# Half of the weight transfers issued by ScalarE instead of SyncE, in an eight-core transformer layer kernel

## The chip, the cores and the metric

The kernel runs on the 8 cores of one Trainium2 chip. Each core computes 32 of the 256 output rows by itself; nothing passes between cores. The metric is the device time in microseconds of the slowest core, the median of three runs.

## The reference

One layer on x of shape (1, 256, 2048), with a memory of 256 rows, all in float32:

```
z = rmsnorm(x) @ w_in                          # 2048 x 5120
u, v = gelu(z[:2048]);  q, k, vd = rest        # gating MLP and differential attention, 8 heads each
h = x + concat(u * (w_s @ norm(v)), diff_attention(q, k, vd)) @ w_out
kv = rmsnorm(mem) @ w_ckv                      # keys k and values v, 2048 x 4096
h = h + softmax(norm(norm(h) @ w_cq) @ norm(k).T) @ v @ w_co
qp = rmsnorm(h) @ peer_wq                      # 8 heads; per half the top 16 of 128 keys, then 16 pairs
h = h + sum over the 16 chosen experts of gate * gelu(norm(h) . U[i]) * V[i]      # per head
```

A core reads all weights (about 142 MB in 512 KB pieces), because every weight meets its 32 own rows, and keys and values are needed for all 256. Then it gathers 32 pairs of rows of U and V for each of its 128 partitions (32 tokens by four groups), 67 MB.

## The kernel before

**Units.** All projections are cut into blocks of 512 output columns, and a block into 8 units (`UNITS`), each with 256 of the 2048 input rows: one transfer of 128 partitions by 4 KB, 512 KB, into one slot of a ring. Blocks are named by a letter and a number: k, q, d, v, u are parts of `w_in` (k: keys, d: attention values, v and u: gating), c is the keys of `w_ckv` and y its values side, o is `w_out`, x is `w_cq`, w is `w_co`, p is `peer_wq`. `SEGMENTS` and the loop of lines 59 to 65 write the order of the 272 units by hand: the segment "k1 q0 q1" gives q0 unit 0, k1 unit 0, q0 unit 1, q0 unit 2, k1 unit 1, and so on. The order is k0; k1 with q0 and q1; d0 with v0 and v1; d1 with u0; u1; c0; c1 with o0 and o1; c2 with o2 and o3; c3 with x0 and x1; x2; x3; y0 to y3; w0 to w3; p0; p1; a pause; p2; p3. `AT[b, r]` is the place of unit r of block b in this order.

**Transfers.** `STREAM` is the list of the 284 transfers in the same order: the 272 weight units, 8 parts of x (256 KB each, one ahead of each unit of k0) and 4 parts of mem (512 KB, ahead of units 0, 2, 4 and 6 of c0). Transfer i goes into slot i % 18 of `raw` (`RAW` = 18). SyncE issues all of them in order: for i of 18 and more it waits until what lay in the slot is used up (semaphore `used`, which TensorE raises once per unit; for parts of x and mem `lo_done`), then issues, and the landing raises `raw_in` of the slot. SyncE also issues memr (2 MB), the keys (1 MB), small tensors and the output. GpSimd issues the gathers on a queue of its own. Numbers that are needed below: transfers 94 to 99 are m2 of mem, c0 unit 4, c0 unit 5, m3 of mem, c0 unit 6, c0 unit 7; transfer 100 is o0 unit 0. Transfers 95, 97 and 99 go into the slots of d1 unit 6, d1 unit 7 and u1 unit 1.

**Two kinds of units.** Units of k, d, c and v are multiplied in split form: ScalarE copies a slot to `w_hi` (line 421, a ring of `NH` = 4), VectorE makes `w_lo` as the rest (line 589) in the slot itself, and TensorE runs three matmuls per piece (lines 918 to 920): 12 per unit of k, d and c, and 6 per unit of v. All others are 2 matmuls a unit straight from the slot (line 928). ScalarE and VectorE work up to `LEAD` = 3 split units ahead: at unit g, ScalarE makes `w_hi` of the third split unit behind it, and for that waits until the transfer has landed and TensorE has used the split unit four places earlier in the ring. Parts of x and mem are split too (lines 430 and 594).

**Walk.** Every compute engine walks `each_unit`: at each place of the order `stream` (the work on the unit), then `side` (attention, norms, turns, at places counted from the end of a block), and at a block's last unit `end`, where ScalarE waits for TensorE's last matmul of the block and copies the result out (lines 445 and 457). Each engine runs its own list strictly in order.

**Tail.** After p1 the first 16 experts are picked by VectorE (the pause), then GpSimd starts the gathers, while p2 and p3 come in. After p3 the rest are picked. The gathers go through a ring of 10 slots.

Of the kernel before, what the change touches and what calls it, by code (L numbers as in the profile page):

```python
# [25 lines left out]
TOK = 256  # L26
# [3 lines left out]
UNITS = KC // PAIR  # L30
# [11 lines left out]
RAW = 18  # L42
# [17 lines left out]
for _s in SEGMENTS:  # L60
    _first, *_others = _s.split()
    _own = [(b, r) for b in _others for r in range(UNITS)]
    for _r in range(UNITS):
        _around = _own[len(_others) * _r:len(_others) * (_r + 1)]
        STEPS += [*_around[:1], (_first, _r), *_around[1:]] if _s != "pause" else [None]
SCHEDULE = [unit for unit in STEPS if unit]
AT = {unit: g for g, unit in enumerate(SCHEDULE)}
# [5 lines left out]
SOURCE = {"u": ("w_in", 0), "v": ("w_in", 2), "q": ("w_in", 4), "k": ("w_in", 6), "d": ("w_in", 8),  # L73
          "c": ("w_ckv", 0), "y": ("w_ckv", 4), "o": ("w_out", 0), "x": ("w_cq", 0), "w": ("w_co", 0), "p": ("peer_wq", 0)}
# [11 lines left out]
PART = {"x": 2, "m": 4}  # L86
STREAM = []
# [14 lines left out]
NTH_SPLIT = {key: n for n, key in enumerate(SPLITS)}  # L102
# [32 lines left out]
def hybrid_layer(nc, x_parts, mem_parts, x_own, mem, small, onehot, rel_bias, w_in, w_ckv, w_out, w_cq, w_co, peer_wq,  # L135
                 keys, peer_u, peer_v, out):
    sources = {"w_in": w_in, "w_ckv": w_ckv, "w_out": w_out, "w_cq": w_cq, "w_co": w_co, "peer_wq": peer_wq}
    ctx = ExitStack()
    with ctx:
        def sb(name, shape, dt=F32):  # L140
            return ctx.enter_context(nc.sbuf_tensor(name, shape, dt))

        def sem(name):
            return ctx.enter_context(nc.semaphore(name))
# [16 lines left out]
        raw = sb("raw", [P, RAW, PAIR * NB])  # L161
# [62 lines left out]
        raw_in = [sem(f"raw_in{s}") for s in range(RAW)]  # L224
        hi_done, lo_done, used, evac = sem("hi_done"), sem("lo_done"), sem("used"), sem("evac")
# [5 lines left out]
        x_squared, x_sums, own_sums = sem("x_squared"), sem("x_sums"), sem("own_sums")  # L231
# [44 lines left out]
        def split_ahead(name, r):  # L276

            g = AT[name, r]
            n = min(BY_STEP[g] + LEAD, HN_UNITS if g <= LAST_HN else len(SPLIT_UNITS))
            return NTH_SPLIT[("w", *SPLIT_UNITS[n - 1])]  # L280
# [11 lines left out]
        GELUS = {(b, r + 1): n for (b, r), n in DOTS.items()}  # L292
        turn_of = {g: i for i, g in enumerate(gathers)}

        block = ctx.enter_context(nc.Block())

        @block.sync
        def _(sp):
            sp.dma_start(smalls[:, 0:KC], small[:, 0:KC]).then_inc(gain_in, 16)
            for i, (kind, b, r) in enumerate(STREAM):  # L300
                if i >= RAW:
                    before, b0, r0 = STREAM[i - RAW]
                    if before == "w":
                        sp.wait_ge(used, AT[b0, r0] + 1)
                    else:
                        sp.wait_ge(lo_done, NTH_SPLIT[before, b0, r0] + 1)
                    if before == "x":
                        sp.wait_ge(x_squared, r0 + 1)
                if kind == "w":
                    name, first = SOURCE[b[0]]  # L310
                    src = sources[name][(first + int(b[1])) * UNITS + r]
                else:
                    src = (x_parts if kind == "x" else mem_parts)[r]
                dst = raw[:, i % RAW, 0:PART["x"] * TOK] if kind == "x" else raw[:, i % RAW]
                sp.dma_start(dst, src).then_inc(raw_in[i % RAW], 16)
                if (kind, b, r) == ("w", "k0", 1):
                    sp.dma_start(smalls[:, KC:], small[:, KC:]).then_inc(small_in, 16)
                if (kind, b, r) == ("w", "k0", 3):
                    sp.dma_start(h[:], x_own).then_inc(own_in, 16)
                if (kind, b, r) == ("w", "d1", 0):  # L320
                    sp.dma_start(memr[:], mem).then_inc(mem_in, 16)
                if (kind, b, r) == ("w", "w0", 7):
                    sp.wait_ge(x_ctx, CROSS_H)
                    sp.dma_start(keysT, keys).then_inc(keys_in, 16)
            sp.wait_ge(res_out, 1)
            sp.dma_start(out, res).then_inc(finished, 16)
            sp.wait_ge(finished, 16)
# [80 lines left out]
        def _(act):  # L408
# [3 lines left out]
            def hi_up_to(last):  # L412
                while nxt[0] <= last:
                    kind, b, r = SPLITS[nxt[0]]
                    i = STREAM.index((kind, b, r))
                    act.wait_ge(raw_in[i % RAW], 16 * (i // RAW + 1))
                    if kind == "w":
                        n = NTH_UNIT[b, r]
                        if n >= NH:
                            act.wait_ge(used, AT[SPLIT_UNITS[n - NH]] + 1)  # L420
                        act.activation(w_hi[:, n % NH], raw[:, i % RAW], ACT.Copy).then_inc(hi_done, 1)  # L421
                    else:
                        if nxt[0] == 0:
                            act.wait_ge(gain_in, 16)
                        if kind == "m" and r == 0:
                            act.wait_ge(used, LAST_HN + 1)
                        gain = G_MIX if kind == "x" else G_MEM
                        for c in range(PART[kind]):
                            k = PART[kind] * r + c
                            ins = act.activation(hn_hi[:, k], raw[:, i % RAW, c * TOK:(c + 1) * TOK], ACT.Copy, scale=smalls[:, gain + k:gain + k + 1])  # L430
                        ins.then_inc(hi_done, 1)
                    nxt[0] += 1

            def stream(name, r):
                hi_up_to(split_ahead(name, r))

            def copy_out(name):

                kind, b = name[0], int(name[1])
                bank = BANK[name]  # L440
                act.wait_ge(used, AT[name, UNITS - 1] + 1)
                if name in TURN:
                    if TURN[name] >= 2:
                        act.wait_ge(turned, TURN[name] - 1)
                    act.activation(y[:, TURN[name] % 2], ps[bank][:], ACT.Copy).then_inc(evac, 1)  # L445
                elif kind == "v":
                    act.activation(v[:, b * NB:(b + 1) * NB], ps[bank][:], ACT.Gelu, scale=rsx[:, 0:1]).then_inc(evac, 1)
                else:
                    dst, rs = {"k": (kd, rsx), "d": (vd, rsx), "c": (None, rsm)}[kind]
                    if name == "c0":  # L450
                        act.wait_ge(mem_norm, 1)
                        act.wait_ge(k_turned, 2)
                    if name == "d0":
                        act.wait_ge(toep_out, 16)
                    for m in range(2):
                        to = k_m[:, b % 2, m] if kind == "c" else dst[:, m, b * NB:(b + 1) * NB]
                        ins = act.activation(to, ps[bank + m][:], ACT.Copy, scale=rs[:, m:m + 1])
                    ins.then_inc(evac, 1)
# [112 lines left out]

            hi_up_to(NTH_SPLIT["w", "k0", LEAD - 1])
            each_unit(stream, end, side)
            for n in range(EARLY, PICKS):
                gelu(n)
# [586 lines left out]
```

## Time and profile before

| | us |
|---|---|
| three runs | 688.51, 688.26, 690.32 |
| median | 688.51 |
| profiled execution, its own time | 688.99 |
| its span, slowest core (core 2) | 687.1 |
| spans of the cores | 682.9 to 687.1 |

| engine | busy us | share of the span |
|---|---|---|
| PE (TensorE matmul) | 497.2 | 72% |
| DVE (VectorE) | 284.3 | 41% |
| ACT (ScalarE) | 178.3 | 26% |
| POOL (GpSimd) | 120.9 | 18% |

The span starts with the first instruction of the core. Shares of a whole span are averages over stages of different kinds; the strip of 40 slices and the tables by stretch below are to be read for each stage. "DMA share" is the mean busy share of the core's 16 DMA engines, and GB/s is what they moved. "SPq" is SyncE as issuer of transfers.

### The profile page before, as it was taken

The numbers are of one execution on the slowest core, as the hardware profiler recorded it, in microseconds if no ns is written. First come the engines' busy times: TensorE is split into PE (matmuls) and PEld (weight loads), VectorE is DVE, ScalarE is ACT, GpSimd is POOL, SyncE is SP. The second block draws the span as 40 slices with busy tenths as digits, with TensorE's granted clock in tenths as the row PEclk, the third lists the DMA queues.
The fourth block names the chain that finished last, engine by engine and source line by source line (L and its number), as shares of the span: only waits on it lengthen the run. The fifth ranks groups of instructions, "written<-read, shape, count | busy, mean of one in ns | idle before, by whom it ended". The sixth has DMA issues, their size and how long they took to land.

```text
span 687.1 us, 6557 instructions; the slowest of 8 cores (682.9 to 687.1 us)
## 1 busy us (share of the span) xinstructions
PE 497.2 (72%) x2512; PEld 267.5 (39%) x2512; DVE 284.3 (41%) x440; ACT 178.3 (26%) x282; POOL 120.9 (18%) x134
## 2 busy tenths in 40 slices
PE   3699999999999998999999586774254333333333
PEld 3466688666666665654654121130130000000000
DVE  4962696642853433323210000123558433333433
ACT  4532566843653332214221000121001000000000
POOL 6912200100000010000000000004333623232300
PEclk9999999999999999999999979998566555555555
DMA  7999999999899999999999999999999999999994
GB/s 238 329 317 302 314 326 331 313 340 292 268 331 310 335 329 316 337 322 316 338 327 318 340 320 324 337 312 336 332 337 320 339 336 335 338 336 331 337 337 155
DMA packets 51359, 219.05 MB, mean 319 GB/s; under 512 B 5997, under 2 KB 6005, under 8 KB 42880
## 3 DMA queue, kind: packets, MB, share of 16 engines
q1 hardware_dynamic: 41760, 150.94, 67.7%
q0 software_dynamic: 9568, 67.69, 29.6%
q8 instruction: 20, 0.33, 0.2%
q14 instruction: 11, 0.09, 0.0%
HBM read 218.34 MB, written 0.27 MB: 318 GB/s over the span
## 4 chain that ended last, share of the span: by engine, by line
PE 42%; DMA 39%; DVE 10%; issue 3%; ACT 3%; POOL 2%; SPq 0%; POOLq 0%; DVEq 0%; ACTq 0%
DMA place<-in_peer_v,index 11%; PE ps L928 10%; PE ps L918 9%; DMA place<-in_peer_u,index 8%; PE ps L919 7%; PE ps L920 7%; DMA raw<-in_w_co 6%; DMA raw<-in_peer_wq 6%; DMA vd<-in_peer_u,index 4%; DVE w_lo L589 3%; PE ps L1065 2%; DMA raw<-in_w_ckv 2%; PE ps L948 2%; DMA raw<-in_x_parts 1%; DVE hn_lo L594 1%
## 5 line engine op out<-in xcount | busy, mean ns | idle before, releaser
L589 DVE TENSOR_TENSOR w_lo<-raw,w_hi 128x1024 fp32r<-128x1024 f32 x80 | 104.6, 1317 | 98.9 <-ACT w_hi L421 98.5
L918 PE MATMUL ps<-w_hi,hn_hi 128*128 128x512 f32 x288 | 121.0, 420 | 20.7 <-DVE w_lo L589 17.4
L919 PE MATMUL ps<-w_lo,hn_hi 128*128 128x512 f32 x288 | 114.3, 397 | 0.0
L920 PE MATMUL ps<-w_hi,hn_lo 128*128 128x512 f32 x288 | 114.1, 396 | 0.0
L421 ACT ACTIVATE w_hi<-raw 128x1024 fp32r<-128x1024 f32 x80 | 84.0, 1057 | 109.3 <-PE ps L920 44.9
L928 PE MATMUL ps<-raw,hg 128*32 128x512 f32 x384 | 79.2, 635 | 8.0 <-DMA raw<-in_peer_wq 8.0
L918 PEld LDWEIGHTS ps<-w_hi,hn_hi 128*128 128x128 f32 x288 | 55.1, 191 | 65.6 <-issue 26.8
L928 PE MATMUL ps<-raw,stat 128*32 128x512 f32 x256 | 53.8, 646 | 15.4 <-DMA raw<-in_w_co 14.4
L920 PEld LDWEIGHTS ps<-w_hi,hn_lo 128*128 128x128 f32 x288 | 55.2, 192 | 12.7
L919 PEld LDWEIGHTS ps<-w_lo,hn_hi 128*128 128x128 f32 x288 | 55.4, 192 | 10.0
L1098 PE MATMUL ps<-place,picked 128*32 128x512 f32 x104 | 24.3, 1021 | 44.8 <-DMA place<-in_peer_v,index 44.8
L567 ACT ACTIVATE act_u<-act_u 128x1 f32<-128x1 f32 x32 | 6.5, 203 | 188.7 <-DVE act_u L707 188.7
L387 POOL TENSOR_TENSOR sqo<-h 128x128 f32<-128x128 f32 x8 | 3.6, 456 | 292.5 <-DVE h L653 292.5
L707 DVE CUSTOM_DVE_ANT_0 place<-place,memr 128x2048 f32<-128x2048 f32 x15 | 34.4, 2291 | 47.3 <-DMA place<-in_peer_u,index 47.3
L948 PE MATMUL ps<-four,y 128*128 128x32 f32 x192 | 27.5, 290 | 27.2 <-ACT y L445 27.2
L445 ACT ACTIVATE y<-ps 128x512 f32<-128x512 f32 x24 | 14.3, 595 | 116.4 <-PE ps L928 116.4
L948 PEld LDWEIGHTS ps<-four,y 128*128 128x128 f32 x192 | 26.2, 208 | 42.2 <-issue 41.6
L1098 PE MATMUL ps<-second,picked 128*32 128x512 f32 x72 | 16.6, 1007 | 35.3 <-DMA second<-in_peer_v,index 31.1
L594 DVE SCALAR_TENSOR_TENSOR hn_lo<-raw,smalls,hn_hi 128x256 fp32r<-128x256 f32 x32 | 23.3, 778 | 18.8 <-ACT hn_hi L430 18.7
L1098 PEld LDWEIGHTS ps<-place,picked 128*32 128x32 f32 x104 | 3.1, 138 | 65.0 <-issue 41.0
L928 PEld LDWEIGHTS ps<-raw,hg 128*32 128x32 f32 x384 | 13.1, 112 | 39.0 <-issue 19.5
L404 POOL DMA_INDIRECT place<-in_peer_u,index x15 | 18.2, 1215 | 54.7 <-DVE index L693 33.5
(210 smaller groups left out, 478.4 us busy)
## 6 DMA issues: line engine op xcount, KB each, us to landing
raw<-in_w_in SPq DMA_DIRECT2D x80, 512.0 KB, 18.5
raw<-in_w_ckv SPq DMA_DIRECT2D x64, 512.0 KB, 12.8
raw<-in_w_out SPq DMA_DIRECT2D x32, 512.0 KB, 10.0
raw<-in_w_cq SPq DMA_DIRECT2D x32, 512.0 KB, 14.0
raw<-in_w_co SPq DMA_DIRECT2D x32, 512.0 KB, 19.8
raw<-in_peer_wq SPq DMA_DIRECT2D x32, 512.0 KB, 19.5
raw<-in_x_parts SPq DMA_DIRECT2D x8, 256.0 KB, 10.7
memr<-in_mem SPq DMA_DIRECT2D x1, 2048.0 KB, 25.1
```

What stands on the lines that cost most here:

```text
L404: pool.indirect_dma_start(out=slots[i % SLOTS], out_offset=None, in_=peer_u if kind == "u" else peer_v, in_offset=bass.IndirectOffsetOnAxi ...
L421: act.activation(w_hi[:, n % NH], raw[:, i % RAW], ACT.Copy).then_inc(hi_done, 1)
L445: act.activation(y[:, TURN[name] % 2], ps[bank][:], ACT.Copy).then_inc(evac, 1)
L589: TT(w_lo[:, i % RAW], raw[:, i % RAW], w_hi[:, NTH_UNIT[b, r] % NH].bitcast(F32), ALU.subtract).then_inc(lo_done, 1)
L594: ins = STT(hn_lo[:, k], raw[:, i % RAW, c * TOK:(c + 1) * TOK], smalls[:, gain + k:gain + k + 1], hn_hi[:, k].bitcast(F32), ALU.mult, ALU ...
L707: dve.tensor_tensor_reduce(row, row, x4, 1.0, 0.0, ALU.mult, ALU.add, act_u[:, n:n + 1]).then_inc(dotted, 1)
L918: pe.matmul(o, sh, wh, start=(k == 0), stop=False)
L919: pe.matmul(o, sh, wl, start=False, stop=False)
L920: ins = pe.matmul(o, sl, wh, start=False, stop=(k == KC - 1))
L928: ins = pe.matmul(ps[bank][q], s, raw[:, i % RAW, kk * NB:(kk + 1) * NB], start=(k < 4), stop=(k >= KC - 4))
L948: ins = pe.matmul(ps[4][:, c * OWN:(c + 1) * OWN], y[:, a % 2, c * P:(c + 1) * P], four[:], start=True, stop=True)
L1098: ins = pe.matmul(ps[0][OWN * s:OWN * (s + 1)], picked[:, n % 4], slots[i % SLOTS][:, s * NB:(s + 1) * NB], start=False, stop=(n == PICKS ...
```

## The change

A function `fetch(eng, i)` holds the waits and the issue of transfer i, for either engine. SyncE issues the first 18 transfers and every even one behind them. The odd ones, 133 of the 266 behind the first 18, are issued by ScalarE on its own hardware queue. Each stands in ScalarE's list at the unit that is three places (`BEHIND`) after the unit whose slot it refills, behind the splitting work of that place and ahead of the side work, with the same waits as before. What is transferred, and into which slot, is unchanged.

```diff
+        def fetch(eng, i):
+            kind, b, r = STREAM[i]
+            if i >= RAW:
+                before, b0, r0 = STREAM[i - RAW]
+                if before == "w":
+                    eng.wait_ge(used, AT[b0, r0] + 1)
+                else:
+                    eng.wait_ge(lo_done, NTH_SPLIT[before, b0, r0] + 1)
+                if before == "x":
+                    eng.wait_ge(x_squared, r0 + 1)
...
+            eng.dma_start(dst, src).then_inc(raw_in[i % RAW], 16)
+
+        BEHIND = 3
+        BY_ACT = {g: [] for g in range(len(SCHEDULE))}
+        for i in range(RAW, len(STREAM)):
+            if i % 2:
+                _kind, _b, _r = STREAM[i - RAW]
+                BY_ACT[AT[_b, _r] + BEHIND].append(i)
...
             for i, (kind, b, r) in enumerate(STREAM):
-                if i >= RAW:
...
-                sp.dma_start(dst, src).then_inc(raw_in[i % RAW], 16)
+                if i < RAW or i % 2 == 0:
+                    fetch(sp, i)
...
             def stream(name, r):
                 hi_up_to(split_ahead(name, r))
+                for i in BY_ACT[AT[name, r]]:
+                    fetch(act, i)
```

## Rows read from the trace of the kernel before

**Rows 1.** The page's strip of 40 equal slices, 17.2 us each: tenths busy, and GB/s.
```profile
PE   3699999999999998999999586774254333333333
DMA  7999999999899999999999999999999999999994
GB/s 238 329 317 302 314 326 331 313 340 292 268 331 310 335 329 316 337 322 316 338 327 318 340 320 324 337 312 336 332 337 320 339 336 335 338 336 331 337 337 155
```

**Rows 2.** The page's DMA queues: packets, MB, share of the 16 engines' span.
```profile
q1 hardware_dynamic: 41760, 150.94, 67.7%
q0 software_dynamic: 9568, 67.69, 29.6%
```

**Rows 3.** The page's chain of work that ended last, by engine.
```profile
PE 42%; DMA 39%; DVE 10%; issue 3%; ACT 3%; POOL 2%; SPq 0%; POOLq 0%; DVEq 0%; ACTq 0%
```

**Rows 4.** Stretches: us, then PE, PEld, DVE, ACT, POOL busy us; clock, DMA share, GB/s.
```profile
75.00:131.00 56.00, 55.37 (x261) 44.71 (x260) 45.27 (x49) 36.82 (x49) 4.73 (x2) 1.00 1.00 324
131.00:166.00 35.00, 35.00 (x154) 21.46 (x155) 12.02 (x13) 15.57 (x24) 1.90 (x1) 1.00 0.97 328
166.00:176.00 10.00, 9.99 (x72) 5.85 (x70) 7.20 (x13) 7.88 (x15) 0.00 (x0) 1.00 0.88 246
176.00:190.00 14.00, 14.00 (x69) 11.03 (x63) 10.89 (x17) 10.40 (x16) 0.00 (x0) 1.00 0.96 284
190.00:370.00 180.00, 174.84 (x1016) 108.15 (x1014) 58.00 (x104) 55.44 (x81) 4.64 (x9) 0.99 1.00 325
372.00:470.00 98.00, 72.89 (x330) 20.19 (x326) 14.40 (x53) 11.24 (x19) 3.75 (x9) 0.93 1.00 327
484.00:500.00 16.00, 3.76 (x17) 1.99 (x17) 9.48 (x12) 1.50 (x6) 6.02 (x5) 0.50 0.98 338
540.00:670.00 130.00, 44.17 (x184) 5.07 (x176) 50.21 (x61) 4.05 (x20) 38.50 (x39) 0.50 0.99 336
```

**Rows 5.** SyncE in order of time, 158.5 to 174: start us, us, what.
```profile
158.97 0.33 SPq L315 DMA_DIRECT2D raw<-in_mem_parts  x1
161.91 1.32 SPq L315 DMA_DIRECT2D raw<-in_w_ckv  x2
165.84 0.33 SPq L315 DMA_DIRECT2D raw<-in_mem_parts  x1
166.84 2.32 SPq L315 DMA_DIRECT2D raw<-in_w_ckv  x2
173.50 0.33 SPq L315 DMA_DIRECT2D raw<-in_w_out  x1
```

**Rows 6.** Issues at 162.9 us: duration ns, and time to landing.
```profile
L315 SPq DMA_DIRECT2D raw<-in_w_ckv x1: 328/328/328, 162.9 to 162.9; - x1
DMA to landing us min/median/max: 7.1/7.1/7.1
```

**Rows 7.** ScalarE in order of time, 162 to 174: start us, us, what, idle before.
```profile
162.91 0.60 ACT L445 ACTIVATE y<-ps 128x512 f32<-128x512 f32 x1 [13.44 <-PE ps L928]
165.85 1.27 ACT L457 ACTIVATE vd<-ps,rsx 128x512 f32<-128x512 f32 x2 [2.34 <-PE ps L920]
...
172.09 1.05 ACT L421 ACTIVATE w_hi<-raw 128x1024 fp32r<-128x1024 f32 x1
```

**Rows 8.** The page's DMA issues: KB each, us to landing.
```profile
out<-raw SPq DMA_DIRECT2D x1, 256.0 KB, 2.0
```

**Rows 9.** Issues from 75 to 131 us: duration ns, and time to landing.
```profile
L315 SPq DMA_DIRECT2D raw<-in_w_in x28: 327/752/3942, 74.6 to 129.4; - x28
DMA to landing us min/median/max: 15.9/19.2/25.9
```

**Rows 10.** Copies to w_hi from 75 to 131 us, and ScalarE's wait there: us, times, longest.
```profile
L421 ACT ACTIVATE w_hi<-raw x26: 1040/1060/1071, 75.2 to 130.6; 128x1024 fp32r<-128x1024 f32 x26
ACT w_hi L421 <- PE ps L920: 15.7, 13, 3.8
```

**Rows 11.** Issues from 460 us on: duration ns, and time to landing.
```profile
L315 SPq DMA_DIRECT2D raw<-in_peer_wq x3: 1041/1435/1625, 459.6 to 462.4; - x3
DMA to landing us min/median/max: 22.4/26.3/29.2
```

**Rows 12.** GpSimd's first gather issue: start us, us, what, idle before.
```profile
471.25 1.05 POOL L404 DMA_INDIRECT place<-in_peer_u,index  x1 [33.47 <-DVE index L693]
```

More of the change, by code:

```diff
@@ L293, in hybrid_layer @@
         turn_of = {g: i for i, g in enumerate(gathers)}
+        def fetch(eng, i):
[8 more added lines that the diff above has]
+                    eng.wait_ge(x_squared, r0 + 1)
+            if kind == "w":
+                name, first = SOURCE[b[0]]
+                src = sources[name][(first + int(b[1])) * UNITS + r]
+            else:
+                src = (x_parts if kind == "x" else mem_parts)[r]
+            dst = raw[:, i % RAW, 0:PART["x"] * TOK] if kind == "x" else raw[:, i % RAW]
+            eng.dma_start(dst, src).then_inc(raw_in[i % RAW], 16)
[5 more added lines that the diff above has]
+                BY_ACT[AT[_b, _r] + BEHIND].append(i)
         block = ctx.enter_context(nc.Block())
@@ L300, in _ @@
             for i, (kind, b, r) in enumerate(STREAM):
-                if i >= RAW:
[L302 to L314, printed above, removed]
-                sp.dma_start(dst, src).then_inc(raw_in[i % RAW], 16)
+                if i < RAW or i % 2 == 0:
+                    fetch(sp, i)
                 if (kind, b, r) == ("w", "k0", 1):
```

## The prediction

> **What bounds the kernel now.** I read the strip of slices first. The DMA engines are at nine tenths or more in every slice but the first, the eleventh and the last, at 300 to 340 GB/s, while TensorE is full in the first half only [rows 1]. The table by stretch says the same more finely: share 1.00 from 75 to 131, from 190 to 370 and from 372 to 470 us, and 0.99 in the gathers [rows 4]. So the kernel is bound by the bytes: 150.94 MB of stream and 67.69 MB of gathers [rows 2] through engines that hardly rest. The chain of waits names TensorE for 42% and DMA for 39% [rows 3], but where TensorE is named, the DMA engines are full as well. The one hole is between 131 and 190 us. There the idle is 35 x 0.03 = 1.1 us, 10 x 0.12 = 1.2 us and 14 x 0.04 = 0.6 us [rows 4]. It exists because TensorE frees slots too slowly in the split stage (100% busy), so that the queue runs out: time to landing is 15.9 to 25.9 us between 75 and 131 [rows 9], but 7.1 us at 163 [rows 6]. This gives the rule for the sum: the bytes are fixed, so a microsecond of DMA idle that is added anywhere ahead of the gathers is a microsecond at the end; a later start of a transfer costs nothing as long as others are queued; and a microsecond that TensorE loses ahead of about 176 us counts too, since the queue is empty then.
>
> **Part 1: the odd transfers are issued later; what idle that adds.** "Three units behind" is not what holds them. ScalarE's list at that place has the split copies first, and these wait for TensorE and for landings. In most of the stream this only shortens a long queue: with 19.2 us to landing and 1.6 us per transfer (512 KB at 324 GB/s [rows 4, 9]) about 12 transfers are queued, and a few withheld ones leave enough. I take 0 there. The bad place is the hole. SyncE issued transfers 95 and 96 from 161.91, 97 at 165.84, and 98 and 99 from 166.84 [rows 5]. Now 95 stands in ScalarE's list behind the copy-out of d1 and five pieces of splitting for c0, the first of which can't start before TensorE has finished d1: ScalarE runs from 165.85 without a break to 172.09 + 1.05 = 173.1 [rows 7]. 95 is thus 11.2 us late, 97 about 7.5, and 99 some 6. SyncE still issues 96 (162.9) and 98. So up to 173.1 there are 97 transfers to serve, 0 to 94 with 96 and 98, where before there were 100. The old kernel had landed its first 97 at 162.9 + 7.1 = 170.0 [rows 6]. The engines then have nothing from 170.0 to 173.1 and the start of a transfer beyond: 256 KB took 2.0 us from issue to landing [rows 8], of which 0.8 us is moving at 327 GB/s [rows 4], so 1.2 us. The idle is 170.0 to 174.3, 4.3 us. The old idle of 166 to 190, 1.2 + 0.6 = 1.8 us, falls into it or is filled by the transfers that are then waiting. Added: 4.3 - 1.8 = 2.5 us. Bounds: nothing if the evens last longer than I count; at most the three withheld transfers, 3 x 1.6 = 4.8 us. I take 2.5, from the instruction times. TensorE itself doesn't wait for them: ScalarE copies c0 unit 4 only once c0 unit 0 is used, and TensorE starts c0 after 176, when 95 is about to land.
>
> **Part 2: the issues take ScalarE's time.** From 75 to 131 us SyncE issued 28 transfers [rows 9], so ScalarE gets 14. The shortest issue takes 0.33 us [rows 6, 9]. ScalarE is busy 36.8 of the 56 us, and 13 of its 26 copies to w_hi come after a wait for TensorE, 15.7 us in all [rows 10]: an issue in such a gap is free. The other half, 7, are in front of a copy that was not waiting, 7 x 0.33 = 2.3 us. TensorE is 55.4 us busy of 56, with matmuls stretched by their feeding, and VectorE is 45.3 [rows 4]; I count half of it as path, 1.1 us. That moves the slots freed up to 176, and so the end. Bounds: 0, and 14 x 0.33 = 4.6 us with no cover. Elsewhere ScalarE is busy 55 of 180 us (190 to 370) and 11 of 98 (372 to 470) [rows 4], or VectorE's queue is the longer one: 0.
>
> **Part 3: the new waits.** Behind a waiting fetch stand ScalarE's side work and the next copy. The fetch waits for the unit three back, the next copy in split stages for about the same or a later unit, and the side work for results of TensorE that come later still. I take 0; the bounds are a few tenths in both directions, as the x and y blocks have side work that might have gone ahead.
>
> **Part 4: two queues.** Up to 18 transfers are now queued, where SyncE's issues of 0.75 us in the median and 3.94 us at the longest [rows 9] show it blocked by a full queue. That wait on SyncE never cost anything. A late odd transfer is not served late if the engines take turns between queues: the last stream transfers took 26.3 and 29.2 us to landing once gathers had been issued from 471.25 on, on another queue [rows 11, 12], against 19.2 before [rows 9]; in one line behind 12 others they would have kept the 19. So an odd one that is issued 6 us late passes over the even ones in line, and TensorE, which takes the units in order, gets it about when it did. I take 0 for arrival order, and 0 for the rate (327 GB/s [rows 4]); for the rate the bounds are the gathers' 336 GB/s [rows 4], which over 150.94 MB would give 461.6 - 449.2 = 12.4 us, and the same size the other way as far as any row excludes it.
>
> The Trainium skill speaks to this too. Its page "DMA: Bandwidth & Descriptors", section "Issuing engines are not separate DMA queues", says that transfers started by different engines run on the same 16 DMA engines, so that a second issuer saves only issuing time. By that rule the rate stays and the sum is mine. The same page, section "Queues, rings and completion order", has each DMA engine take turns between its queues by packets; the trace agrees with its 26.3 and 29.2 us. With one common line instead, odd units would come some 6 us late into the start of the d block, and the sum would be higher by what of this TensorE can't cover.
>
> **The sum.** 2.5 + 1.1 = 3.6 us. The profiled execution took 688.99 us, so 692.6 by its measure; it stands 0.5 us above the median of the runs, 688.51, and on the median I forecast 692.1 us.
>
> **Rivals.**
> *No change: the hole is refilled (689.3 us).* The withheld transfers make the queue longer from 174 on, when it was short. From 190 to 370 the rate is 325, with a longer queue from 372 on 327 [rows 4]. If queue length does that, 180 x 2/325 = 1.1 us come back, and issues that all fall in gaps cost nothing: 2.5 - 1.1 = 1.4, less the rest of the evens' reserve, about 0.8. Against it: both shares are already 1.00. Chance 0.24.
> *Faster: two queues raise the rate (685.8 us).* Place: all of the stream from 27 us on. With gathers and stream side by side the engines moved 338 GB/s, against 327 for the stream alone; but gathers alone make 336 [rows 4], and they are 8 KB pieces, so the mixture proves little. Price at half the way, 331.5 GB/s: 461.6 - 455.3 = 6.3 us, less 3.6, so 2.7 us faster. It decides from a gain of 3.6/461.6 = 0.8%, at 329.6 GB/s. Chance 0.22.
> *Slower by much: ScalarE is blocked in its issues (697.3 us).* If ScalarE's issues last as SyncE's did between 75 and 131, it is 7 x 0.75 = 5.3 us, and two long ones of 3.94 us which no gap covers, 7.9; half of 13.2 is 6.6 us in place of 1.1, in all 9.1; rounded down, as some of its gaps are 3.8 us long, 8.8. For it: SyncE's own rows. Against it: only nine transfers can be on each queue, and 12 were needed to block. Chance 0.12.
>
> **How the numbers follow.** My forecast has a chance of 0.42 and its own range of 690 to 695.5. This measurement can tell about 0.3%, 2.1 us, from no change. Slower by more: 0.38 of my case and the 0.12, 0.50. Within: 0.04 of my case and the 0.24, 0.28. Faster: 0.22. The range of 684.5 to 698.5 leaves out the far end of the rate cases (336 GB/s or as much the other way) and ScalarE without any cover.
>
> **What would show it.** Part 1: the first issue on ScalarE's queue behind 160 us is at about 173, and the share of 166 to 176 us falls from 0.88 to about 0.6. Part 2: ScalarE's issues last about 0.33 us between 75 and 131, and d1 ends about 1 us later. Part 4: from 372 to 470 still 327 GB/s. The prediction is wrong if that rate differs by 1%, if ScalarE's issues take a microsecond or more, or if the share in the hole doesn't fall.

## The result, and the profile after

The changed kernel takes 694.55 us (median of 9 runs, 693.17 to 695.97); the kernel before, run beside it, 689.12 us (10 runs, 687.95 to 690.32). The ratio is 1.0077, 95% interval 1.0065 to 1.009: 5.4 us slower. The forecast was 692.1 us, 3.6 us above the old median. The profiled execution took 693.22 us, the one before 688.99. Some executions, of the kernel before as of the others, are 2 to 7% longer, with part of the cores at a lower granted clock; the ratios given leave them out.

The page of the changed kernel: the strip of 40 slices (17.3 us each), the queues (packets, MB, share of the 16 engines' span) and the chain that ended last.

```profile
PE   3798999999999999799999675764155333333333
DMA  8999999997799999999999999999999999999995
GB/s 241 327 318 313 317 315 324 329 319 247 209 315 310 333 330 320 329 327 306 327 330 324 332 326 323 333 321 336 333 331 332 337 337 332 333 336 335 333 340 211
q1 hardware_dynamic: 22608, 81.20, 36.8%
q10 hardware_dynamic: 19152, 69.74, 30.6%
q0 software_dynamic: 9568, 67.69, 29.0%
DMA 52%; PE 30%; DVE 8%; issue 3%; ACT 3%; SPq 2%; POOL 2%; ACTq 0%; POOLq 0%; DVEq 0%
```

The bytes are those of before: 81.20 + 69.74 = 150.94 MB in two queues instead of one [rows 2]. The two weak slices of the old strip, 292 and 268 GB/s, have become 247 and 209 [rows 1], and the chain has moved from TensorE (42 to 30%) to the DMA engines (39 to 52%) [rows 3]. The table by stretch (us; PE, PEld, DVE, ACT, POOL busy us; clock, DMA share, GB/s), after:

```profile
60.00:75.00 15.00, 12.83 (x63) 8.01 (x55) 3.87 (x4) 3.65 (x4) 4.41 (x8) 0.89 0.97 288
...
131.00:166.00 35.00, 35.00 (x162) 22.11 (x161) 14.54 (x15) 17.07 (x25) 1.90 (x1) 1.00 0.94 303
166.00:176.00 10.00, 10.00 (x61) 7.49 (x61) 4.59 (x8) 7.52 (x15) 0.00 (x0) 0.91 0.63 213
176.00:190.00 14.00, 14.00 (x63) 7.62 (x60) 9.36 (x15) 6.43 (x12) 0.00 (x0) 0.82 0.74 212
190.00:370.00 180.00, 172.35 (x965) 108.69 (x963) 60.95 (x110) 58.60 (x85) 4.67 (x9) 0.98 0.99 323
372.00:470.00 98.00, 67.14 (x391) 24.23 (x392) 11.58 (x42) 9.87 (x16) 3.76 (x9) 0.88 1.00 328
```

The share from 166 to 176 us is 0.63, from 176 to 190 it is 0.74; before 0.88 and 0.96 [rows 4]. From 372 to 470 the rate is 328 GB/s, before 327. So the hole is deeper and the rate the same, as forecast. What the forecast didn't have is the first row: a TensorE that loses 2.17 us at full feeding, and a granted clock of 0.89, ahead of 75 us. The same stretch of the kernel before:

```profile
60.00:75.00 15.00, 15.00 (x83) 9.05 (x82) 2.70 (x5) 3.66 (x4) 4.41 (x8) 1.00 1.00 284
```

This is where the lateness begins. The times at which TensorE has used each unit, core 2 of both traces, in us (issued, landed and used, each with its difference from before):

```
transfer, unit    issued by   issued        landed         used by TensorE
 25  q0, 6        ScalarE     38.0 (+11.3)   48.4 (+3.3)    57.0 (-1.3)
 29  k1, 4        ScalarE     40.8 (+3.1)    54.7 (+1.9)    63.8 (-1.3)
 30  q1, 1        SyncE       34.3 (-3.8)    53.2 (-0.8)    68.1 (+1.1)
 32  k1, 5        SyncE       37.6 (-3.3)    57.1 (-0.5)    72.6 (+2.7)
 34  q1, 4        SyncE       42.9 (-1.3)    60.6 (-0.2)    73.6 (+2.7)
 35  k1, 6        ScalarE     54.7 (+7.2)    64.3 (+2.3)    76.5 (+2.7)
 62  d0, 7        SyncE       92.2 (+2.7)   109.6 (+1.0)   132.0 (+2.6)
```

The lateness goes from -1.3 over +1.1 to +2.7 us and stays there. In one place of 9 us TensorE falls behind by 4.0 us, and none of the units used there had landed too late for TensorE itself. What it waited for is seen in ScalarE's order of time in the changed kernel (start us, us, what, idle before and what ended it):

```profile
54.68 1.06 ACT L435 ACTIVATE w_hi<-raw 128x1024 fp32r<-128x1024 f32 x1 [5.09 <-DMA raw<-in_w_in]
54.69 1.00 ACTq L312 DMA_DIRECT2D raw<-in_w_in  x2
...
64.31 1.06 ACT L435 ACTIVATE w_hi<-raw 128x1024 fp32r<-128x1024 f32 x1 [6.13 <-DMA raw<-in_w_in]
64.32 1.03 ACTq L312 DMA_DIRECT2D raw<-in_w_in  x2
65.28 0.58 ACT L461 ACTIVATE y<-ps 128x512 f32<-128x512 f32 x1
```

and in TensorE's:

```profile
63.45 0.39 PE L936 MATMUL ps<-w_hi,hn_lo 128*128 128x512 f32 x1
66.00 1.05 PE L964 MATMUL ps<-four,y 128*128 128x32 f32 x8 [2.17 <-ACT y L461]
...
69.57 0.63 PE L935 MATMUL ps<-w_lo,hn_hi 128*128 128x512 f32 x1
70.00 0.63 PE L936 MATMUL ps<-w_hi,hn_lo 128*128 128x512 f32 x1
```

Before:

```profile
62.07 1.06 ACT L421 ACTIVATE w_hi<-raw 128x1024 fp32r<-128x1024 f32 x1 [3.39 <-DMA raw<-in_w_in]
63.03 0.58 ACT L445 ACTIVATE y<-ps 128x512 f32<-128x512 f32 x1
```

The chain of causes is this. Transfer 35 (k1, 6) has a slot from 46.2 us on, but its issue stands in ScalarE's list behind a copy that waits for a landing until 54.68. It lands at 64.3, 2.3 us later than before, although it was issued 7.2 us later. ScalarE stands 6.13 us waiting for it, and the copy-out of block q0 (L461), whose input has been ready since 60.9 us, stands behind it. TensorE's turn of q0 (L964) needs that copy: 2.17 us idle, where it had none. Behind this idle time TensorE runs at the lower of its two levels (1.2 of 2.4 GHz) from some 68 to 71.5 us: eight matmuls start 0.43 us apart instead of 0.23, 1.6 us more. 2.2 + 1.6 make most of the 4.0.

It is no peculiarity of one core. The turn waited 1.93, 1.05, 2.17, 2.08, 1.65, 2.57, 0.38 and 2.21 us on cores 0 to 7. The end of u1 unit 1, for whose slot the last of the transfers of the hole, 99, has to wait, came at 171.9 us in the mean of the cores (169.8 to 173.3), before at 168.4 (167.8 to 168.8): 3.4 us late.

### The profile page after: what moved, and what is told of

Read it like the earlier page. It is cut to its first block, busy times and chain, and to the rows that moved or that the text cites. A ratio compares the mean times of both kernels' runs of the same rounds, so it can differ in the third digit from the quotient of the medians.

```text
span 691.3 us, 6557 instructions; the slowest of 8 cores (685.5 to 691.3 us)
## 1 busy us (share of the span) xinstructions
PE 491.5 (71%) x2512; PEld 271.1 (39%) x2512; DVE 284.4 (41%) x440; ACT 178.0 (26%) x282; POOL 129.6 (19%) x134
## 3 DMA queue, kind: packets, MB, share of 16 engines
q1 hardware_dynamic: 22608, 81.20, 36.8%
q10 hardware_dynamic: 19152, 69.74, 30.6%
## 4 chain that ended last, share of the span: by engine, by line
DMA 52%; PE 30%; DVE 8%; issue 3%; ACT 3%; SPq 2%; POOL 2%; ACTq 0%; POOLq 0%; DVEq 0%
DMA place<-in_peer_v,index 11%; DMA raw<-in_w_ckv 11%; DMA place<-in_peer_u,index 8%; PE ps L944 8%; DMA raw<-in_w_in 7%; DMA raw<-in_w_co 6%; PE ps L934 5%; DMA vd<-in_peer_u,index 4%; PE ps L936 4%; PE ps L935 4%; DMA raw<-in_peer_wq 4%; PE ps L1081 2%; DVE w_lo L605 2%; PE ps L964 2%; SPq L312 2%
## 5 line engine op out<-in xcount | busy, mean ns | idle before, releaser
L435 ACT ACTIVATE w_hi<-raw 128x1024 fp32r<-128x1024 f32 x80 | 83.9, 1057 | 118.4 <-DMA raw<-in_w_ckv 51.8
L944 PE MATMUL ps<-raw,hg 128*32 128x512 f32 x384 | 74.9, 648 | 12.5 <-DMA raw<-in_peer_wq 11.8
L944 PE MATMUL ps<-raw,stat 128*32 128x512 f32 x256 | 48.7, 686 | 19.6 <-DMA raw<-in_w_co 18.9
L935 PEld LDWEIGHTS ps<-w_lo,hn_hi 128*128 128x128 f32 x288 | 55.8, 194 | 10.1
L964 PE MATMUL ps<-four,y 128*128 128x32 f32 x192 | 27.9, 292 | 29.8 <-ACT y L461 29.8
L964 PEld LDWEIGHTS ps<-four,y 128*128 128x128 f32 x192 | 26.5, 211 | 45.2 <-issue 44.5
L461 ACT ACTIVATE y<-ps 128x512 f32<-128x512 f32 x24 | 14.3, 594 | 112.4 <-PE ps L944 112.4
L418 POOL DMA_INDIRECT place<-in_peer_u,index x15 | 21.9, 1462 | 55.9 <-DVE index L709 33.5
L1114 PEld LDWEIGHTS ps<-place,picked 128*32 128x32 f32 x104 | 3.1, 135 | 64.5 <-DVE picked L893 37.4
```

Source lines behind the costliest of these rows:

```text
L418: pool.indirect_dma_start(out=slots[i % SLOTS], out_offset=None, in_=peer_u if kind == "u" else peer_v, in_offset=bass.IndirectOffsetOnAxi ...
L935: pe.matmul(o, sh, wl, start=False, stop=False)
L944: ins = pe.matmul(ps[bank][q], s, raw[:, i % RAW, kk * NB:(kk + 1) * NB], start=(k < 4), stop=(k >= KC - 4))
L964: ins = pe.matmul(ps[4][:, c * OWN:(c + 1) * OWN], y[:, a % 2, c * P:(c + 1) * P], four[:], start=True, stop=True)
L1114: ins = pe.matmul(ps[0][OWN * s:OWN * (s + 1)], picked[:, n % 4], slots[i % SLOTS][:, s * NB:(s + 1) * NB], start=False, stop=(n == PICKS ...
```

## The experiments

Two theories stood after the result. One, "the side work": a late landing of an odd split unit holds ScalarE's copies and through them TensorE, ahead of 75 us. Two, the forecast's: the transfers withheld around 166 us open the hole. The runs were made on two other chips. On one, where the kernel before took 682 us, ran the early part, the first runs of the hole and of the late part, and the kernel with 4-byte transfers; on the other, where it took 683 to 684 us, all the rest. Each ratio is against the kernel before on the same chip. The lateness given is that of u1 unit 1, mean of 8 cores, against the kernels of the same chip whose TensorE is on time: 167.9 us on the first (three kernels), 168.1 on the second (167.8 to 168.4, five kernels).

### One part of the change alone

Each of these gives ScalarE only a part of the odd transfers; SyncE issues the others, as before. The edit against the changed kernel, here for the early part:

```diff
-            if i % 2:
+            if i % 2 and (i < 88):
                 ...
+                ON_ACT.add(i)
...
-                if i < RAW or i % 2 == 0:
+                if i not in ON_ACT:
                     fetch(sp, i)
```

**Transfers up to 87 (35 on ScalarE), all ahead of the hole.**

> ScalarE issues only the 35 odd transfers 19 to 87; SyncE issues all others, as before. Theory 1 (TensorE is late: ScalarE waits for late-landing odd units of k1, its copy-out of q0 and with it TensorE's turn stand behind that wait, and what TensorE loses before 165 us becomes DMA idle between 160 and 190 us): about 3.2 us slower than before, and u1 unit 1 is used about 3 us later than before on most cores. Rival A (the transfers withheld in the hole are all of it): same as before, within 1 us. Rival B (two queues lower the transfer rate in proportion to what goes through both): 35 of 133, so 1.4 us slower.

Measured: 1.0026 (1.0006 to 1.0046), 1.8 us slower; u1 unit 1 at 169.8, 2.0 us late. The forecasts of 3.2 us and 3 us were too high, but time is lost without any transfer withheld at the hole.

**Transfers 88 to 111 (the hole), and a repeat.**

> ScalarE issues only the 12 odd transfers 89 to 111, around the stretch where the DMA engines run out of work. Theory 1 with a second part for withheld transfers 95, 97 and 99: about 2 us slower than before, TensorE on time up to u1 unit 1. Rival A (the hole is all of it): the whole 5.4 us. Rival B (rate): 12 of 133, 0.5 us slower.

This gave a single time, 682.18 us, and no interval; TensorE was on time (167.9). It was therefore run again:

> Again ScalarE issues only the 12 odd transfers 89 to 111, since the first comparison had too few usable runs. Theory 1 with a part for what is withheld in the hole: 1 to 2 us slower, TensorE on time up to u1 unit 1 (168 to 169 us). If it is as before within 0.7 us, all of the loss is TensorE's lateness from the early part.

Measured: 1.0002 (0.9988 to 1.0016), 0.1 us (-0.8 to 1.1), with TensorE on time (168.3). The hole is there all the same; one line of the table by stretch of this kernel (core 4):

```profile
165.00:170.00 5.00, 5.00 (x30) 2.77 (x28) 0.62 (x2) 3.58 (x7) 0.00 (x0) 1.00 0.35 116
```

The share is 0.35 in the worst 5 us. Over 131 to 195 us the mean share of the 8 cores is 0.889, against 0.927 in the kernel with TensorE pushed at 320 us (below), whose transfers are issued as before: 64 x 0.038 = 2.4 us of idle added, about the 2.5 that I had worked out. But the time doesn't show it. The traced execution of this run was itself a long one, 685.87 us; that of the first run of the same kernel took 682.18 us with a share of 0.896, that of the late part on the same chip 682.58 with 0.926. The premise that every microsecond of idle is one at the end is refuted at this place. The bytes say where it is made good. Against the kernel pushed at 325 us, the mean rate of the 8 cores is 290 instead of 306 GB/s from 131 to 170 us, then 280 instead of 270 to 195 us, and 331 instead of 325 to 230 us; 0.57 MB are missing at 170 us, and 0.11 MB, or 0.3 us, at 230. The withheld transfers are moved in time that the engines have left behind the hole.

**Transfers from 112 on, and a repeat.**

> ScalarE issues only the 86 odd transfers 113 to 283, where the queue of transfers never runs empty. Theory 1: same as before within 0.7 us, although the odd issues are as late as in the changed kernel. Rival B (two queues lower the rate): 86 of 133, so 3.5 us slower. Rival C (two queues raise the rate, and the loss of the early part hides it): 2 us faster or more.

Two times, 682.58 and 683.93 us, no interval. Again:

> Again ScalarE issues only the 86 odd transfers 113 to 283. Theory 1: same as before within 0.7 us. Rival B (two queues lower the rate in proportion to their bytes): 2.7 us slower.

Measured: 1.0014 (0.9999 to 1.0028), 1.0 us slower, at the edge of what can be told from no change.

The harm of k1 is in this part a second time, where c3 begins. TensorE's first matmul of c3 waits for the copy-out of c2, and that stands in ScalarE's list behind the copy of a unit of c3 that has to land. The changed kernel, ScalarE and then TensorE (core 2):

```profile
278.68 1.06 ACT L435 ACTIVATE w_hi<-raw 128x1024 fp32r<-128x1024 f32 x1 [5.14 <-DMA raw<-in_w_ckv]
279.64 1.25 ACT L473 ACTIVATE second<-ps,rsm 128x512 f32<-128x512 f32 x2
280.94 0.80 PE L934 MATMUL ps<-w_hi,hn_hi 128*128 128x512 f32 x1 [4.97 <-ACT second L473]
```

Before:

```profile
270.55 1.06 ACT L421 ACTIVATE w_hi<-raw 128x1024 fp32r<-128x1024 f32 x1 [4.19 <-DMA raw<-in_w_ckv]
271.51 1.25 ACT L457 ACTIVATE second<-ps,rsm 128x512 f32<-128x512 f32 x2
272.81 0.80 PE L918 MATMUL ps<-w_hi,hn_hi 128*128 128x512 f32 x1 [2.49 <-ACT second L457]
```

In the mean of the cores this wait is 4.6 us in the changed kernel and 2.4 before, and TensorE's lateness goes from 4.9 to 8.0 us there. In the kernel with the late part alone TensorE is on time at the end of c2 and 3.0 us late one unit of c3 later. What these 3 us cost at the end is small: see the bytes below.

**The whole change again, on this chip.**

> The changed kernel once more, beside the others of this group, on the same chip. All theories: about 5 us slower than before. If the parts are additive, it is the early part, the hole and the late part together.

Measured: 1.0061 (1.0043 to 1.0079), 4.2 us slower (2.9 to 5.4); u1 unit 1 2.3 us late. The parts make 1.8 (on the other of the two chips) + 0.1 + 1.0 = 2.9. The intervals meet; some of the difference may be an interaction.

### Is it the wait for a split landing?

The early part again, but only with transfers of units that aren't split (12, of the q and u blocks). Their landing releases TensorE and not ScalarE:

```diff
+            if i % 2 and (i < 88 and STREAM[i][1][0] not in SPLIT):
```

> ScalarE issues only those odd transfers from 19 to 87 that hold units it doesn't split (q and u, 12 transfers); SyncE issues all others. They are as late as in the changed kernel, but ScalarE doesn't wait for their landing, so its copy-outs aren't held up. Theory 1 (what costs is ScalarE's wait for late-landing split units, with the copy-out of q0 behind it): TensorE has used u1 unit 1 within 0.5 us of the old time (168 to 169 us), and the time is as before within 1 us. Rival E (any late odd transfer, or the second queue as such, makes TensorE late): u1 unit 1 is 1 us late or more, as with all 35 early ones.

Measured: 1.001 (0.9993 to 1.0028), 0.7 us; u1 unit 1 at 168.4, on time within 0.5 us. Yet transfers 19, 25 and 27 were issued 8, 11.3 and 9.3 us late here too (core 2). ScalarE's order of time in this kernel (core 1):

```profile
59.73 1.06 ACT L437 ACTIVATE w_hi<-raw 128x1024 fp32r<-128x1024 f32 x1 [5.33 <-DMA raw<-in_w_in]
...
63.69 1.06 ACT L437 ACTIVATE w_hi<-raw 128x1024 fp32r<-128x1024 f32 x1 [2.90 <-DMA raw<-in_w_in]
64.65 0.58 ACT L463 ACTIVATE y<-ps 128x512 f32<-128x512 f32 x1
```

The wait of 2.90 us is not to be set against the 6.13, as another of 5.33 went ahead of it; what counts is when the copy-out begins, and how long TensorE's turn waits for it. Means of the cores, in us:

| kernel | k1 unit 6 lands | copy-out of q0 begins | TensorE's turn waits |
|---|---|---|---|
| before, chip of the result | 61.4 | 62.4 | 0 |
| pushed at 325 us (on time) | 60.0 | 61.4 | 0 |
| early part, plain units only | 62.6 | 63.6 | 0.24 |
| early part | 63.2 | 64.2 | 0.86 |
| whole change again | 63.8 | 64.8 | 1.23 |
| changed kernel, chip of the result | 64.5 | 65.5 | 1.75 |

TensorE comes to its turn at about 64 us, so a copy-out that begins by 63.6 does next to nothing, and every further lateness is felt. The test is less clean than it was meant to be: k1 unit 6 lands 2.7 us later here than in the kernel pushed at 325 us, although SyncE issues it when it did (0.2 us later in the mean). Plain units that were issued late passed over it. So late issue of plain units, up to 11 us, costs next to nothing here, and what TensorE loses goes with the landing of the split unit. The 23 split ones alone were not run, and with 12 transfers in place of 35 the number on the second queue differs too.

### What is a microsecond of TensorE worth?

The kernel before, with 12 needless 128 x 128 matmuls (2.94 us) at about 57 us, eight places behind the end of k0; then the same at about 325 us.

```diff
+                if (name, r) == ("k0", 8):
+                    pe.wait_ge(evac, NUM["k0"] + 1)
+                    for _ in range(12):
+                        pe.matmul(ps[6][:, 0:P], ones_v[:], ident[:], start=True, stop=True)
```

> The kernel before, with 12 needless matmuls (128x128, about 3.3 us in all) on TensorE at about 60 us, in the segment of k1, q0 and q1; their result is not used. It tests the law of my sum: what TensorE loses before 165 us comes back as DMA idle between 160 and 190 us and as time at the end. Theory 1: 2.5 to 3.5 us slower, and u1 unit 1 is used 3 us later. Rival F (slack of the later stages takes it up, since the DMA engines are the bound): same as before within 0.7 us.

> The kernel before, with the same 12 needless matmuls at about 320 us, in block x3, where about eight transfers are queued. Theory 1: same as before within 0.7 us, since the queue never runs empty there. Rival G (TensorE's time counts everywhere ahead of 370 us, as the chain of waits names it there): 3 us slower.

Early: 1.0064 (1.0049 to 1.008), 4.4 us slower, u1 unit 1 3.6 us late: 1.2 us at the end for each microsecond there (0.9 to 1.5 by the interval). Late: 0.9997 (0.9986 to 1.0008), nothing, though TensorE lost 2.7 us there on every core. So TensorE's time counts ahead of 176 us and not at 325, where the table by stretch [rows 4] has the engines at a share of 1.00. The change's 3.4 us would by this make 4.1 of its 5.4 us, and in its repeat 2.3 us make 2.8 of 4.2. This is a price carried over from one kernel to another, not a measurement of the change.

The bytes moved say the same by another way. MB by the time given, mean of the 8 cores, added up from the rates by stretch, good to about 0.1 MB:

| kernel | 131 us | 170 | 195 | 230 | 370 | 470 |
|---|---|---|---|---|---|---|
| before | 40.5 | 52.9 | 59.8 | 71.2 | 116.9 | 149.7 |
| changed | 40.4 | 51.8 | 58.3 | 69.4 | 115.1 | 147.8 |
| pushed at 325 us | 41.2 | 53.1 | 59.9 | 71.2 | 117.5 | 150.6 |
| pushed at 57 us | 41.1 | 52.1 | 58.5 | 69.8 | 116.1 | 149.3 |
| hole alone | 41.2 | 52.5 | 59.5 | 71.1 | 117.3 | 150.4 |

(The first two rows are from one chip, the last three from another.) At 230 us the changed kernel is 1.74 MB behind, 5.3 us at 327 GB/s, and at 470 us 5.7, while at the end the two traced executions are 4.2 us apart: all of the loss is there by 230 us, and the 3 us that TensorE loses at c3 add a few tenths at most. The kernel pushed at 57 us is 4.3 us behind at 230 and stays so; the one with the hole alone has caught up.

### The waits and issues on ScalarE by themselves

SyncE issues everything; ScalarE makes the same 133 waits in the same places, and behind each a transfer of 4 bytes.

```diff
-                if i < RAW or i % 2 == 0:
-                    fetch(sp, i)
+                fetch(sp, i)
...
-                    fetch(act, i)
+                    before, b0, r0 = STREAM[i - RAW]
+                    ... the same wait_ge as in fetch, on act
+                    act.dma_start(tick[0:1, n:n + 1], small[0:1, n:n + 1]).then_inc(ticked, 16)
```

> SyncE issues all transfers as before; ScalarE makes the same 133 waits at the same places and issues there a transfer of 4 bytes into a buffer that nobody reads, in place of the 512 KB one. It prices waits and issues of ScalarE alone, with every real transfer on time. Theory 1: same as before within 0.7 us. The step of my forecast that counted 7 uncovered issues of 0.33 us: 1.1 us slower. Rival D (issues block ScalarE for about a microsecond each): 4 us slower or more.

Two times, 686.3 and 688.0 us, and no interval, so its total is not judged; but both lie above all eight of the kernel before there (680.0 to 683.5), where the same within 0.7 us was expected. u1 unit 1 came at 167.9, on time, and so did y1 unit 7, at 360.8 (361.4 in the kernel with the hole alone): up to there the waits and the issuing cost nothing. By the end of p1 TensorE is 3.4 us behind that kernel; the cause of this is open. Then the waits without any transfer:

> SyncE issues all transfers; ScalarE only makes the 133 waits at the same places. Theory 1: same as before within 0.7 us. Rival I (the waits hold up ScalarE's side work): 1 us slower or more, with TensorE late at d0 unit 7.

Measured: 1.0115 (1.008 to 1.015), 7.9 us slower, which neither theory had. TensorE was on time up to 303 us. ScalarE of core 0 in this kernel:

```profile
304.54 1.28 ACT L559 ACT_TABLE_LOAD   x1 [5.92 <-DVE cst L853]
...
336.13 1.28 ACT L589 ACT_TABLE_LOAD   x1 [12.10 <-PE ps L1057]
```

and in the kernel before, core 0:

```profile
305.54 1.28 ACT L540 ACT_TABLE_LOAD   x1
311.47 0.47 ACT L540 ACTIVATE vd<-ps,cst 32x256 f32<-32x256 f32 x1 [4.65 <-DVE cst L834]
```

The table load used to be done while ScalarE waited for its data; with a bare wait added ahead, it came behind the data's wait, 1.28 us on the path each time. In the kernel with 4-byte transfers it stayed ahead. On core 0 TensorE's clock then fell to the lower level, from 325.6 to 349.5 us:

```profile
330.00:340.00 10.00, 10.00 (x38) 6.49 (x38) 1.63 (x4) 1.57 (x2) 0.00 (x0) 0.50 1.01 330
340.00:350.00 10.00, 10.00 (x46) 6.65 (x47) 1.10 (x2) 1.61 (x2) 0.00 (x0) 0.53 0.42 148
```

The stage from c3 unit 6 to x3 unit 7 takes 32.7 us on every core of the kernel before. Here it takes 34.7 on three cores and 44.6 to 45.6 on the other five, and these five are the ones whose TensorE ran at the lower level for 24 us. The moved table loads are on both kinds (seen on cores 0, 2 and 5), so by themselves they cost 2.0 us there, and the clock some 10 more. Why it fell on five cores and not on three isn't shown. So this run prices moved table loads and a lower clock, not the waits. It also bounds the run at 325 us above: there 3 us were free, but twelve empty the slots' queue, and the share falls to 0.42.

### Issue earlier, to land earlier?

If late issue of the odd split units is the harm, issuing them sooner might heal it: one unit behind the last use in place of three, and ahead of the copies rather than behind them.

```diff
-        BEHIND = 3
+        BEHIND = 1
...
-                hi_up_to(split_ahead(name, r))
                 ...
                     fetch(act, i)
+                hi_up_to(split_ahead(name, r))
```

> The changed kernel with its odd issues one unit behind the last use of the slot instead of three, and ahead of the splitting work of that place instead of behind it. Theory 1 (ScalarE is held by the landing of the split unit it is to copy next, a third split unit ahead, so the distance in the list hardly matters): 3 us slower than before or more, with TensorE late at d0 unit 7 (134 us or later on most cores). Rival H (the distance of three units is the cost): as before within 1 us.

Measured: 1.0125 (1.0105 to 1.0144), 8.5 us slower, the worst of all; u1 unit 1 7.3 us late. From its chain of waits (core 7; start us, us, what) and ScalarE's order of time:

```profile
26.11 24.92 DMA raw<-in_w_in
...
51.06 1.06 ACT L435 ACTIVATE w_hi<-raw 128x1024 fp32r<-128x1024 f32 x1 [6.88 <-DMA raw<-in_w_in]
51.07 0.33 ACTq L312 DMA_DIRECT2D raw<-in_w_in  x1
52.13 1.28 ACT L586 ACT_TABLE_LOAD   x1
53.42 0.26 ACT L586 ACTIVATE rsx<-ps,eps 128x2 f32<-128x2 f32 x1
```

Two things were changed at once here, the distance and the order. Now it is an even one, k1 unit 3, from SyncE: issued at 26.1, it lands 24.92 us later, at 51.0; before, that core issued it 2.5 us later and had it 4.5 us sooner. Transfer 25, issued at 28.7 on ScalarE's short queue, landed at 37.7, after 9.0 us and 6.9 us sooner than before. It is the first harm with the roles exchanged: what was issued later on the short queue passes over what stands in the long one; ScalarE waits, the copy, table load and root behind it wait, and VectorE and TensorE (5.4 us, one wait) behind these. TensorE's clock from 50 to 60 us was 0.66.

## Why the prediction was right, and where it was not

Slower, by 5.4 us where I had 3.6, inside the likeliest case's own range of 690 to 695.5. The direction and the size came out, but the 3.6 was made of the wrong two terms; that it came near is luck.

**Part 1, the hole (2.5 us).** The idle was forecast well and its price was not. Of the three withheld transfers 95 was issued 7.3 us later than before, not 11.2, 97 3.7, not 7.5, and 99 10.1, not "some 6"; 2.6 us of each is TensorE's lateness. 95 and 97 came early because ScalarE's queue issues before the activations ahead of it have been carried out (last section). 99 came late because it stood behind side work, a root that waited for TensorE until 178.88. The first issue behind 160 us is at 160.59 already, so that marker missed; the second, 0.63 in place of 0.88, was met. 35 x 0.06 + 10 x 0.37 + 14 x 0.26 = 9.4 us of idle in the shown core, against 2.9 before; but this includes what the late TensorE withholds. The part's own share, with TensorE on time, was 2.4 us of idle, and 0.1 us of time (-0.8 to 1.1) in place of 2.5, as the bytes were made up by 230 us. What failed is the rule "a microsecond of DMA idle that is added anywhere ahead of the gathers is a microsecond at the end". The other half of the same rule, that what TensorE loses ahead of about 176 us counts, held: 3.6 us cost 4.4.

**Part 2, the issue time (1.1 us).** Also 0. The issues last what was forecast; issues from 75 to 131 us, after (duration ns, time to landing):

```profile
L312 ACTq DMA_DIRECT2D raw<-in_w_in x14: 334/334/357, 77.4 to 128.9; - x14
L312 SPq DMA_DIRECT2D raw<-in_w_in x13: 327/328/328, 77.5 to 127.0; - x13
DMA to landing us min/median/max: 12.5/18.4/24.8
```

But they don't stand in front of a copy: in the rows at 54.68 and 64.31 above an issue and its activation start within 0.01 us of each other. The d1 block did end later, but by the 2.7 us with which it began: TensorE's lateness is the same at q1 unit 4 and at d0 unit 7. The kernel with the 4-byte transfers, on time to u1 unit 1, says the same.

**Part 3, the waits (0).** This held up to 361 us, by the same kernel. Behind that it is open: that kernel fell behind from there on, and the bare waits moved the table loads.

**Part 4, two queues.** The rate: 0, as forecast (328 and 327 GB/s). The order of arrival is the step that failed. I had the turn-taking right and wrote that "TensorE, which takes the units in order, gets it about when it did". About is the error. A transfer issued 7.2 us late did land only 2.3 us late, but 2.3 us was more than ScalarE had in hand, and I asked only who takes the data (TensorE), not who waits for it first (ScalarE) and what stands in that list behind the wait: a copy-out for which TensorE needs to go on. The same happened again at c3. This term, 0 in the sum, measured 3.4 us of TensorE up to u1 unit 1, worth about 4.1 us by the price found at 57 us. The sum's 3.6 came close by luck: two terms too high stood beside one too low.

The Trainium skill, page "DMA: Bandwidth & Descriptors", section "Queues, rings and completion order", has each DMA engine go around its queues packet by packet; by that rule a transfer in the short queue overtakes the long one. The runs agree: 24.92 us to landing in SyncE's queue beside 9.0 us in ScalarE's, for transfers issued 2.5 us apart. I had read from it that a late transfer is not lost, and not that an early one is passed over.

**The rivals.** "No change" had the hole refilled; for the hole alone that is what came, and its mechanism was seen in the bytes. A higher rate is excluded by 328 GB/s. "ScalarE is blocked in its issues" fell at 0.33 us. None of them had the mechanism that decided.

## What to carry to other kernels

When one stream is dealt to two issuers, list the arrival order and not the bytes alone: with two queues, as here, when a transfer lands depends on how many stand in each queue and no longer on the order of issue alone. Then ask of each late unit which engine waits for it first, and read on in that engine's list: the harm is done by the small copy behind the wait. And price an idle gap in a saturated resource by a run that makes only the gap; here 2.4 us of idle DMA cost nothing that could be measured, while 3 us of TensorE at 57 us cost 4.4 and at 325 us nothing.

## What the runs showed of the hardware that I had not expected

**ScalarE's issues don't wait for activations queued ahead of them.** In the kernel's text the five pieces of splitting for c0 stand ahead of the issues of 95 and 97. In the changed kernel's trace:

```profile
168.46 1.26 ACT L473 ACTIVATE vd<-ps,rsx 128x512 f32<-128x512 f32 x2 [2.35 <-PE ps L936]
169.17 0.33 ACTq L312 DMA_DIRECT2D raw<-in_w_ckv  x1
169.55 0.45 ACTq L312 DMA_DIRECT2D raw<-in_mem_parts  x1
169.62 1.69 ACT L444 ACTIVATE hn_hi<-raw,smalls 128x256 fp32r<-128x256 f32 x4
171.21 1.99 ACT L435 ACTIVATE w_hi<-raw 128x1024 fp32r<-128x1024 f32 x2
```

Both are issued before the first of those pieces is begun. The list is strictly in order for the issuing, not for the carrying out.

**A blocked SyncE.** With all transfers on one queue SyncE's issues lasted up to 3.94 us [rows 9]; with two queues 0.33 us each in that stretch. Nothing was gained by it.

**A short idle of TensorE can be followed by a longer stretch at its lower clock level.** After 2.17 us of idle, 3.4 us at 1.2 GHz on core 2; on cores 2, 3, 4, 5 and 7 (idle 1.65 to 2.57 us) such stretches lasted 3.4 to 6.9 us. On the others there was none, on core 0 not even after 1.93 us. On core 2 the idle time was so charged nearly twice.
